# Three memory value units of layer 0 moved into the state-space stage of a two-layer hybrid decoder step

## The diff under test

Units 5, 6 and 7 of layer 0 are taken out of `pe_memkv`. Unit 5 is made between the chunk states and the kernel taps of the first batch, unit 6 at the head of the loop's first batch and unit 7 at the head of its second. ScalarE's copies move along. The three units and the first GLU unit all take slot 0 of the ring, each loaded when the one before is done; the load of the first GLU unit comes two batches later. `memT` lies in the buffer of `hT`, and VectorE no longer waits for unit 7 before it clears the taps' buffer.

```diff
-        def unit(*key):
-            units[key] = len(units)
+        def unit(*key, slot=None):
+            unit_at[0] += 1
+            if slot is not None and unit_at[0] % 2 != slot:
+                unit_at[0] += 1
+            units[key] = unit_at[0]
+
+        def unit_before(n):
+            while n >= 2:
+                n -= 2
+                if n in unit_end:
+                    return unit_end[n]
+            return None
...
-        plan_memkv(0)
+        plan_memkv(0, 5)
...
-        for name in "UQWK":
+        for name in "UQW":
             plan_four(name, 0)
+        plan_kv(0, 5, 0)
+        plan_four("K", 0)
         for k in range(NB):
+            if k in (0, 1):
+                plan_kv(0, 6 + k, 0)
...
-        memT = mKT0[:, KT * NM:].rearrange("p (f m) -> p f m", f=KT)
+        memT = hflat[:, 4 * T:4 * T + KT * NM].rearrange("p (f m) -> p f m", f=KT)
...
             if k == 0:
                 L.need("consts_ready", 1)
-                full(L, ("kv", 0, 7))
                 L.settle()
...
+        def pe_kv(pe, l, j):
+            t = nc.tensor
+            b = fill(pe, ("kv", l, j))
+            uready(pe, ("kv", l, j))
+            w = uslot(("kv", l, j), KT)
+            for c in range(2):
+                for k in range(KT):
+                    ins = t.matmul(b[:, 256 * c:256 * c + 256], mT(l)[:, k, P * c:P * c + P], w[:, k, :],
+                                   start=(k == 0), stop=(k == KT - 1))
+            filled(("kv", l, j), ins)
...
+        def a_value(L, l, jj):
+            b = full(L, ("kv", l, 4 + jj))
+            free(L, ("kv", l, 4 + jj), nc.scalar.activation(
+                mV[:, l, :, 256 * jj:256 * jj + 256], b[:, :].rearrange("p (c n) -> p c n", c=2), ACT.Copy))
...
-            for j in range(2, 8):
+            for j in range(2, 6):
...
-            load_unit(sp, a["ssm_w_glu"][0], ("glu", 0, 0), KT, slice(0, D), cols(0))
             for k in range(NB):
                 if k + 1 < NB:
                     sp_x8(sp, 1, k + 1)
+                if k < 2:
+                    load_unit(sp, a["mem_w_kv"][0], ("kv", 0, 6 + k), KT, slice(0, D), cols(6 + k))
+                elif k == 2:
+                    load_unit(sp, a["ssm_w_glu"][0], ("glu", 0, 0), KT, slice(0, D), cols(0))
                 sp_toeplitz(sp, k)
...
-            a_memkv(L, 0)
+            a_memkv(L, 0, 5)
+            a_root8(L)
             a_norm8(L, 0)
             a_q(L, 0)
+            a_value(L, 0, 1)
             a_taps(L, 0)
             a_norm8(L, 1)
             for k in range(NB):
+                if k in (0, 1):
+                    a_value(L, 0, 2 + k)
...
-            pe_memkv(pe, 0)
+            pe_memkv(pe, 0, 5)
             pe_uq(pe, 0)
             pe_w(pe, 0)
+            pe_kv(pe, 0, 5)
             pe_k(pe, 0)
             for k in range(NB):
+                if k in (0, 1):
+                    pe_kv(pe, 0, 6 + k)
                 if k + 1 < NB:
                     pe_uq(pe, k + 1)
```

More of the change, by code:

```diff
@@ L137, in piece @@
             return PIECES * l + (key[0] if len(key) == 1 else FT + 4 * key[0] + 2 * key[1] + key[2])
-        unit_end = {}
-        def unit(*key):
-            units[key] = len(units)
+        unit_end, unit_at = {}, [-1]
+        def unit(*key, slot=None):
[9 more added lines that the diff above has]
+            return None
         def ends(n=None):
             m = newest[0]
-            unit_end[len(units) - 1] = (f"bank_full{m % 8}", m // 8 + 1)
+            unit_end[unit_at[0]] = (f"bank_full{m % 8}", m // 8 + 1)
         def projection_ends(l, n):
             q = 2 * MH * l + n
-            unit_end[len(units) - 1] = (f"mw_split{q % 2}", q // 2 + 1)
+            unit_end[unit_at[0]] = (f"mw_split{q % 2}", q // 2 + 1)
         def split_ends(q):
-            unit_end[len(units) - 1] = (f"w_split{q % 2}", q // 2 + 1)
+            unit_end[unit_at[0]] = (f"w_split{q % 2}", q // 2 + 1)
         def fill(pe, key):
@@ L198, in hybrid_step, with plan_kv, plan_memkv @@
             item("cT", i)
-        def plan_memkv(l):
+        def plan_kv(l, j, slot=None):
+            item("kv", l, j)
+            unit("kv", l, j, slot=slot)
+            ends()
+            if 1 <= j <= 4:
+                item("mkT", l, j - 1)
+        def plan_memkv(l, last=8):
             for f in range(KT // 2):
                 item("memT", l, f)
[L203 to L208, removed]
-        plan_memkv(0)
+            for j in range(last):
+                plan_kv(l, j)
+        plan_memkv(0, 5)
         def plan_four(name, k, r=range(4)):
@@ L232, in plan_resid @@
             for j in range(4):
-                unit(name, j, 0)
+                unit(name, j, 0, slot=0 if (name, j) == ("glu", 0) else None)
                 for m in range(2):
@@ L470, in load_unit @@
             n = units[key]
-            if n >= 2:
-                sp.wait_ge(S(unit_end[n - 2][0]), unit_end[n - 2][1])
+            free_at = unit_before(n)
+            if free_at:
+                sp.wait_ge(S(free_at[0]), free_at[1])
             sp.dma_start(uslot(key, kt), src[rows, cols].rearrange("(k p) n -> p k n", p=P)) \
@@ L1217, in v_mem_norm, with pe_memkv @@
                       "mnat_ready" if c else None)
-        def pe_memkv(pe, l):
+        def pe_memkv(pe, l, last=8):
             t = nc.tensor
@@ L1229, in pe_memkv, with a_memkv @@
                 landed(pe, ("memT", l, f2))
[L1230 to L1246, removed]
+            for j in range(last):
+                pe_kv(pe, l, j)
+        def pe_kv(pe, l, j):
[8 more added lines that the diff above has]
+            filled(("kv", l, j), ins)
+            if 1 <= j <= 4:
+                pe.wait_ge(S("mk_ready"), 4 * l + j)
+                b = fill(pe, ("mkT", l, j - 1))
+                for q in range(4):
+                    ins = t.transpose(b[:, P * q:P * q + P], kout[:, q % 2, P * (q // 2):P * (q // 2) + P], ident[:])
+                filled(("mkT", l, j - 1), ins)
+        def a_value(L, l, jj):
+            b = full(L, ("kv", l, 4 + jj))
+            free(L, ("kv", l, 4 + jj), nc.scalar.activation(
+                mV[:, l, :, 256 * jj:256 * jj + 256], b[:, :].rearrange("p (c n) -> p c n", c=2), ACT.Copy))
+        def a_memkv(L, l, last=8):
             s = nc.scalar
@@ L1254, in a_memkv @@
                                                       scale=g_memin(l, 2 * f2 + 1)))
-            for j in range(8):
+            for j in range(last):
                 if l == 1 and j == 4:
                     a_tiles(L, "glu", 0, lambda m: g_mem(0, m))
-                elif l == 0 and j == 5:
-                    a_root8(L)
-                b = full(L, ("kv", l, j))
                 if j < 4:
+                    b = full(L, ("kv", l, j))
                     if 4 * l + j > 0:
@@ L1273, in a_memkv @@
                 else:
-                    jj = j - 4
-                    free(L, ("kv", l, j), s.activation(
-                        mV[:, l, :, 256 * jj:256 * jj + 256], b[:, :].rearrange("p (c n) -> p c n", c=2), ACT.Copy))
+                    a_value(L, l, j - 4)
         def v_memkv(L, l, between=()):
```

## The computation

```python
def mem_kv(mem, g_in, w_kv, k_g):
    bt = mem.shape[0]
    kv = (rms_norm(mem, g_in) @ w_kv).reshape(bt, N_MEM, 2, MEM_HEADS, MEM_HEAD_DIM)
    return rms_norm(kv[:, :, 0], k_g), kv[:, :, 1]

def trunk(...):
    for i in range(DEPTH):
        h = rms_norm(x, p['norm_mix_g'][i])
        if i % N_MIXERS == 0:
            y, hr, hi = ssm_mixer(h, ...)          # state-space layer, GELU, GLU
        else:
            y, nk, nv = attn_mixer(h, ...)
        x = x + y
        x = x + mem_attn(rms_norm(x, p['norm_mem_g'][i]), mem_k[i], mem_v[i], ...)
        x = x + swiglu(rms_norm(x, p['norm_ffn_g'][i]), p['ffn_w_in'][i], p['ffn_w_out'][i])
```

## The kernel as it stood

| | |
|---|---|
| time, median of 3 runs | 2126.06 us (2124.6 to 2132.63) |
| span of the profiled execution | 2129.7 us |
| TensorE matmul busy | 1908.2 us (90%) |
| VectorE busy | 1033.7 us (49%) |
| ScalarE busy | 709.9 us (33%) |
| layer 0's unit matmuls (line 1236, `ring,mKT`) | 35.4 to 120.3 us |

### Profiler output for the unedited kernel

One profiled execution on the slowest core, in us unless ns is written; L12 is line 12 of the kernel. 1 busy time (PEld: TensorE's weight loads), 2 busy tenths in 40 slices (PEclk: granted clock), 3 DMA queues, 4 the chain that ended last, 5 costly groups with the idle time before them and its releaser, 6 DMA issues.

```text
span 2129.7 us, 35051 instructions
## 1 busy us (share of the span) xinstructions
PE 1908.2 (90%) x14822; PEld 1737.4 (82%) x14822; DVE 1033.7 (49%) x1763; ACT 709.9 (33%) x1195; POOL 161.2 (8%) x205
## 2 busy tenths in 40 slices
PE   5657699988899999999999997888887899999998
PEld 4556688874699999999999996643774799999998
DVE  6759722465254334524788517731565254343522
ACT  4323213433143333313434327620333243332311
POOL 1234200001000000001000100231001000000000
PEclk9878799998899999999999999988999899999999
DMA  5523324533332323221122321494434332323131
GB/s 143 160 65 48 61 85 137 180 123 123 113 99 79 98 79 97 72 93 56 60 80 77 108 92 56 135 253 141 148 119 136 114 87 80 98 79 111 59 106 45
DMA packets 219528, 218.00 MB, mean 102 GB/s; under 512 B 16965, under 2 KB 202769, under 8 KB 217361
## 3 DMA queue, kind: packets, MB, share of 16 engines
q1 hardware_dynamic: 201296, 142.61, 23.6%
q0 software_dynamic: 17120, 70.13, 10.2%
q10 hardware_dynamic: 992, 3.54, 0.5%
HBM read 200.23 MB, written 11.83 MB: 100 GB/s over the span
## 4 chain that ended last, share of the span: by engine, by line
PE 59%; DVE 8%; DMA 4%; ACT 2%; issue 1%; POOL 0%; DVEq 0%; ACTq 0%; SPq 0%; POOLq 0%
PE ps L1526 48%; PE ps L2300 3%; DMA arena<-in_cache_swa_v_dram 2%; DVE arena L597 2%; DMA arena<-in_cache_mem_v_dram 2%; PE ps L1314 1%; DVE arena L2542 1%; DMA arena<-in_cache_swa_k_dram 1%; PE ps L2701 1%; ACT arena L2572 1%; DVE ring_r L2219 1%; PE ps L1856 1%; PE ps L2636 1%; PE ps L2289 1%; PE ps L1829 1%
## 5 line engine op out<-in xcount | busy, mean ns | idle before, releaser
L1526 PE MATMUL ps<-h_ffn_r,w_parts_r 128*128 128x272 f32 x3328 | 557.3, 288 | 1.5 <-DVE w_parts_r L1519 1.5
L1526 PEld LDWEIGHTS ps<-h_ffn_r,w_parts_r 128*128 128x128 f32 x3328 | 469.8, 188 | 2.1 <-DVE w_parts_r L1519 1.9
L1526 PE MATMUL ps<-h_lo_r,w_parts_r 128*128 128x272 f32 x1920 | 379.9, 288 | 0.9 <-DVE act_lo_r L1618 0.9
L1526 PEld LDWEIGHTS ps<-h_lo_r,w_parts_r 128*128 128x128 f32 x1920 | 294.9, 188 | 1.3 <-DVE act_lo_r L1618 1.3
L1513 ACT ACTIVATE w_parts_r<-ring 128x2048 fp32r<-128x2048 f32 (+1 forms) x76 | 128.5, 1691 | 343.0 <-PE ps L1526 343.0
L1519 DVE TENSOR_TENSOR w_parts_r<-ring,w_parts_r 128x2048 fp32r<-128x2048 f32 (+1 forms) x76 | 152.9, 2012 | 119.5 <-ACT w_parts_r L1513 118.9
L1634 DVE TENSOR_TENSOR arena<-ps,rstd 128x272 f32<-128x272 f32 (+1 forms) x176 | 69.2, 436 | 286.4 <-PE ps L1526 286.4
L575 DVE TENSOR_TENSOR arena<-arena 128x32 f32<-128x32 f32 (+7 forms) x238 | 135.5, 578 | 24.6 <-ACT arena L1912 17.2
L1526 PE MATMUL ps<-act_lo_r,w_parts_r 128*128 128x272 f32 x704 | 145.2, 288 | 0.0
L597 DVE RECIPROCAL arena<-arena 128x544 f32<-128x544 f32 (+4 forms) x43 | 115.8, 2694 | 12.2 <-ACT arena L1902 7.6
L1526 PEld LDWEIGHTS ps<-act_lo_r,w_parts_r 128*128 128x128 f32 x704 | 110.5, 188 | 0.0
(11 more groups left out here) (393 smaller groups left out, 3277.1 us busy)
## 6 DMA issues: line engine op xcount, KB each, us to landing
ring<-in_ffn_w_in_dram SPq DMA_DIRECT2D x88, 512.0 KB, 5.0
ring<-in_ffn_w_out_dram SPq DMA_DIRECT2D x16, 1408.0 KB, 6.3
ring<-in_attn_w_qkv_dram SPq DMA_DIRECT2D x18, 1024.0 KB, 5.0
ring<-in_mem_w_kv_dram SPq DMA_DIRECT2D x16, 1024.0 KB, 6.0
arena<-in_cache_mem_k_dram POOLq DMA_DIRECT2D x16, 1024.0 KB, 5.5
arena<-in_cache_mem_v_dram POOLq DMA_DIRECT2D x16, 1024.0 KB, 6.7
ring<-in_mem_w_q_dram SPq DMA_DIRECT2D x8, 1024.0 KB, 6.3
ring<-in_mem_w_o_dram SPq DMA_DIRECT2D x8, 1024.0 KB, 5.6
```

The source lines that it names most:

```text
L1526: last = [t.matmul(outs[h], wp[:, k, cs], x[:, half(h)], start=start and n == 0, stop=stop and n == 2) for h in range(2)]
```

## Measured

The edit saved 1.3% of the run time.

| | before | after |
|---|---|---|
| time, median of 4 runs | 2125.33 us (2123.51 to 2132.63) | 2100.51 us (2098.05 to 2107.19) |
| ratio, 95% interval | | 0.9874 (0.9847 to 0.9901) |
| span of the profiled execution | 2129.7 us | 2100.1 us |

The kernel is 1.26% faster, 26.8 us by the ratio (1 - 0.9874 of 2125.33) and 24.8 us by the medians. The forecast was 20 us.

The account below looks back on a forecast made before the run. VectorE was taken as the bound from the first transposes on (28.69 us busy of 30), after idling 22.21 us behind TensorE's units. 2126 - 22.2 idle + 2 given back = 2106 us, range 2100 to 2116; faster by over 0.5% 0.91.

Parts of the forecast that it names:

- The path: First batch: units 5 to 7 (22.64 us of TensorE) leave the road to the first transposes; VectorE goes straight on at 103.1 us.
- the sum: Whole kernel: 2126 us less 22.2 us of VectorE idle time plus 2 us given back, 2106 us.
- The idle stretch "falls away" whole: VectorE between last rotation products and first transposes: normalization ends near 99.1, transposes near 101.5, so all 22.2 us idle go.
- I give back 2 us: Moved units: 2 us lost to unit 6's weights, fetched only after unit 5, and a lower clock among short matmuls.
- Unit 5 is longer than TensorE's 5.9 us wait: Ahead of the taps: unit 5 exceeds its hole by some 1.6 us, hidden as VectorE reads taps 9.5 us after their start.
- The strongest way to the other side: Units between normalization and transposes delay VectorE 22.6 us, late weights add 5: near 2131 us; within 0.5% 0.07, slower 0.02.
- The low end of the range: Whole kernel: the fastest time allowed, 2100 us, against a forecast of 2106 us.

## Afterwards

### Why the gain was larger than forecast

The main cause of the gain is that VectorE's idle stretch of 22.2 us ahead of the first batch of the state-space layer is gone. TensorE and ScalarE work through their lists in order, and value units 5 to 7 stood in them ahead of the normalization and the transposes that VectorE waited for. With them moved, the stage from the copy of unit 4 (the last unit that stays ahead of the batch) to the start of the GLU fell from 174.18 to 150.12 us, by 24.06 us, of which 22.2 are that idle stretch. With unit 5 alone put back, the stage grew by 10.7 us and VectorE's wait came back with 9.32 us. With the new buffer and the dropped wait alone, without the new order, VectorE still waited 20.68 us and the time did not change clear of noise: ratio 1.0 (0.9976 to 1.0023), an interval of 5 us either way.

The forecast was 2126 - 22.2 + 2 = 2106 us, a gain of 20 us, in a range of 2100 to 2116 us. The kernel's median is 2100.51 us, and by the ratio of 0.9874 it is 26.8 us faster, which from 2126.06 us is 2099.3, just below the range. The same kernel in a second series came out at 0.9879 (0.9862 to 0.9895), or 25.8 us. The path was right; two terms of the sum failed. The 2 us put down as given back measured 0.2 us, and the small waits right behind the idle stretch, 1.95 us, were put at nothing. Step by step:

- The idle stretch "falls away" whole: right. VectorE went from its last rotation products to the U copies (it takes the transposed inputs out of PSUM) with no wait. The normalization ran beside the rotations (both start at 93.50 us) and the transposes began at 96.85 us, 4 us before VectorE was free.
- The sum stopped at that one wait: a term was missing. Right behind it VectorE waited another 0.40 and 1.01 us for the next (Q) transposes, and its U copies took 1.90 us at TensorE's pace against 1.55. From the U copies to the first product it took 4.73 us before and 2.78 us after, 1.95 us that belong to the same cause.
- "I give back 2 us" for unit 6's late weights and a lower clock: too much, it measured 0.2 us. From VectorE's first product to the GLU the stage took 137.83 us before and 138.01 after. With the three units cut to an eighth of their matmuls the stage took 150.46 us, no less than with whole units. The weights that are fetched only when unit 5 is done made TensorE wait 0.44 us. The clock went the other way: the long matmuls of the units ran at a granted clock of 1.00, and a batch that had 0.77 before had 0.94 after.
- Unit 5 is longer than TensorE's 5.9 us wait ahead of the taps in which it was to run, but this is hidden: right. It ran from 107.43 to 114.6 us, the taps were made by 119.5 us, and VectorE read them at 122.09.
- The strongest way to the other side, in which the units hold VectorE up in each batch by 22.6 us in all, did not come about: VectorE was busy 28.72 us of 30 in the same batch, with 28.69 before.
- The low end of the range lay only 6 us under the forecast. With the two wrong terms put right (22.2 + 1.95 + 0) the sum gives 24.1 us, or 2102 us, and that kernel's own runs spread from 2098.05 to 2107.19 us. Two executions of the same program copied unit 4 at 91.36 and at 94.01 us, and took 217.44 and 220.97 us between two weight loads of layer 1. Over the six traces this last stretch took from 210.81 to 221.16 us, and the shortest was that of the kernel before with the new buffer and the dropped wait alone. Such scatter had to be in the range. Whether any of the 2 to 3 us between the stage's 24.06 and the ratios' 25.8 and 26.8 is more than scatter stays open; both intervals hold 24.

The Trainium skill, page "Perfetto Trace Analysis", section "Optimization Strategy", says that where the most contended engine changes over time, interleaving the regimes may help. This case agrees: a stretch in which TensorE was busy 22.64 us and VectorE idle was laid into one in which VectorE is busy 28.7 us of 30 and TensorE 20.9, and the stage lost 24.06 us.

### What to carry to other kernels

When one engine's list holds work that nothing waits for ahead of work that the bounding engine needs, the gain of moving it is the whole idle stretch of that engine up to the first operation that no longer waits, small waits behind the large one included. What the moved work costs in its new place is read from the holes of its engine there and from when its result is read: compare its length with the hole plus that slack, and if it fits, put nothing down as given back (here it measured 0.2 us). Before setting a range, look at how far stages that the change does not touch differ from one execution to the next (here by up to 10 us between two loads of layer 1).

### What the runs showed of the hardware

Next to whole units the small matmuls ran at the higher of TensorE's two clock levels (1.2 and 2.4 GHz). In the changed kernel the first 32 tap matmuls after unit 5 took 1.92 us, and the granted clock was 1.00; with the units cut to 4 matmul records each they came after a wait of 3.93 us and took 3.60 us at 0.50. In the changed kernel, after a wait of 5.09 us and through the transposes that follow (96.85 to 103.8 us), the granted clock was 0.50; over unit 5 it was 1.00, and over the transposes right behind unit 6 as well, whose 16 records took 1.17 us and not the 2.18 us of the first batch. The rows are of the changed kernel but the third, which is of the kernel with the cut units. The columns of the stretches are as in the table of the batch above: window, its length, busy us with counts of PE, PEld, DVE, ACT and POOL, granted clock, DMA share and GB/s.

```profile
107.43:114.53 7.10, 7.10 (x35) 6.01 (x32) 6.38 (x10) 0.00 (x0) 1.75 (x2) 1.00 0.00 0
114.53:119.90 5.37, 3.85 (x65) 3.18 (x64) 4.85 (x16) 1.92 (x4) 5.06 (x5) 1.00 0.62 195
117.00:120.60 3.60, 3.60 (x32) 2.28 (x32) 2.82 (x6) 0.00 (x0) 3.36 (x3) 0.50 0.22 74
96.85:103.80 6.95, 5.59 (x32) 5.19 (x32) 6.85 (x11) 1.19 (x2) 0.00 (x0) 0.50 0.38 89
126.94:128.10 1.16, 1.16 (x17) 1.02 (x15) 1.13 (x2) 0.60 (x1) 1.08 (x2) 1.00 0.76 88
126.94 1.17 PE L1090 MATMUL ps<-ident,arena 72*128 72x72 f32 x16
```

The Trainium skill, page "TensorE: Matmul & The Clock Gate", section "Part 4: PE-mode transpose", says that the full clock does not engage for TensorE's transpose mode. The 0.50 of the first batch would fit, but the 1.00 right behind unit 6 does not, so the trace decides: these transposes do run at the full clock. Whether they use the mode that the page means, no run shows. The lower clock did not lengthen the stage: with the cut units it was 0.67 over 47 us against 0.85, and the stage took 150.46 against 150.12 us.

Unit 5 put back ahead of the batch waited 5.13 us for its weights and then took 8.83 us at a granted clock of 0.81; in its hole, right behind other matmuls, it took 7.17 us at 1.00. Unit 6 waited only 0.44 us and took 7.14 us.

```profile
102.16:111.00 8.84, 8.83 (x32) 7.12 (x32) 3.82 (x4) 0.00 (x0) 0.00 (x0) 0.81 0.00 0
```

The point at which unit 4 is done scatters more than expected: its place in the lists is the same in all these programs, and it was copied between 91.36 and 98.41 us in six traces. Ahead of it the waits for weights differ: unit 2 waited 5.02 us for its own in the trace with the earliest copy and 8.65 us in the one with the latest.
